# Latent and context attention of one layer merged into one stage, with GpSimd scaling the first softmax and VectorE mixing the two one unit later

**Profile.** One profiled execution on the slowest core, in us unless ns is written; L12 is line 12 of the kernel. 1 busy time (PEld: TensorE's weight loads), 2 busy tenths in 40 slices (PEclk: granted clock), 3 DMA queues, 4 the chain that ended last, 5 costly groups with the idle time before them and its releaser, 6 DMA issues. The chain is left out here.

```text
span 4133.4 us, 45791 instructions
## 1 busy us (share of the span) xinstructions
PE 3705.0 (90%) x18442; PEld 2960.2 (72%) x18442; DVE 2066.0 (50%) x3080; ACT 872.8 (21%) x1697; POOL 1419.3 (34%) x612
## 2 busy tenths in 40 slices
PE   7897889999989889968999888888999888888998
PEld 3773467888878688857878466767888566777887
DVE  5796443223456366673233377763133477753132
ACT  2214312100021333301100343511000243511001
POOL 2321043235553100015455222245445222334454
PEclk9998789999999999989999899999999899999999
DMA  4534212212222000012332221123322321213332
GB/s 163 162 124 174 77 41 75 64 53 65 67 57 82 29 1 1 38 53 76 97 95 72 74 71 46 39 74 87 97 88 70 85 57 46 62 52 97 97 92 72
DMA packets 400351, 306.80 MB, mean 74 GB/s; under 512 B 11228, under 2 KB 367782, under 8 KB 399559
## 3 DMA queue, kind: packets, MB, share of 16 engines
q1 hardware_dynamic: 398040, 303.37, 24.4%
q10 hardware_dynamic: 2095, 0.44, 0.1%
HBM read 297.48 MB, written 6.29 MB: 73 GB/s over the span
## 5 line engine op out<-in xcount | busy, mean ns | idle before, releaser
L410 POOL TENSOR_TENSOR low<-raw,high 128x1024 fp32r<-128x1024 f32 (+1 forms) x437 | 1064.7, 2438 | 1437.3 <-DVE high L331 1437.3
L470 PE MATMUL scores<-high 128*128 128x512 f32 (+1 forms) x2464 | 949.2, 385 | 109.0 <-POOL low L410 82.6
L470 PE MATMUL scores<-low,high 128*128 128x512 f32 (+1 forms) x2464 | 935.2, 380 | 0.0
L470 PE MATMUL scores<-high,low 128*128 128x512 f32 (+1 forms) x2464 | 933.4, 379 | 0.0
L331 DVE CAST high<-raw 128x1024 fp32r<-128x1024 f32 (+1 forms) x437 | 414.3, 949 | 691.0 <-PE scores L470 375.9
L470 PE MATMUL bank<-high 128*128 128x512 f32 (+1 forms) x1792 | 666.7, 372 | 36.8 <-POOL low L410 26.9
L470 PE MATMUL bank<-low,high 128*128 128x512 f32 (+1 forms) x1792 | 663.5, 370 | 0.0
L470 PE MATMUL bank<-high,low 128*128 128x512 f32 (+1 forms) x1792 | 662.5, 370 | 0.0
L470 PEld LDWEIGHTS scores<-high 128*128 128x128 f32 x2464 | 475.8, 193 | 211.2 <-POOL low L410 87.8
L470 PEld LDWEIGHTS scores<-high,low 128*128 128x128 f32 x2464 | 473.9, 192 | 88.5
L470 PEld LDWEIGHTS scores<-low,high 128*128 128x128 f32 x2464 | 475.8, 193 | 84.4 <-issue 0.5
(11 more groups left out here) (581 smaller groups left out, 4358.6 us busy)
## 6 DMA issues: line engine op xcount, KB each, us to landing
raw<-in_mlp_w SPq DMA_DIRECT2D x128, 512.0 KB, 4.0
raw<-in_w_in SPq DMA_DIRECT2D x76, 512.0 KB, 3.9
ring<-in_ada_w SPq DMA_DIRECT2D x32, 1024.0 KB, 7.3
raw<-in_w_gate SPq DMA_DIRECT2D x44, 512.0 KB, 4.0
raw<-in_w_up SPq DMA_DIRECT2D x44, 512.0 KB, 3.9
raw<-in_w_down SPq DMA_DIRECT2D x40, 512.0 KB, 3.5
mix<-in_ada_w SPq DMA_DIRECT2D x16, 1024.0 KB, 7.1
raw<-in_od_w_in SPq DMA_DIRECT2D x29, 512.0 KB, 3.9
```

The costliest lines, as they stand in the source:

```text
L410: pool.tensor_tensor(tile(low, u), tile(raw, u), tile(high, u).bitcast(F32), ALU.subtract)\
L470: mm = pe.matmul(out(p), stationary, moving, start=(k0 + k == 0 and i == 0), stop=(k0 + k == job.kc - 1 and i == len(pairs) - 1))
```

**Timings so far.**

| what | us |
| --- | --- |
| median of three runs | 4137.01 |
| the profiled execution, and its span | 4135.23, 4133.4 |
| first row maximum of the latent stage starts | 361.85 |
| turn of latent unit 0 ends | 376.3 |
| last store of the latent stage ends | 475.2 |
| first row maximum of the context stage starts | 476.6 |
| last store of the context stage ends | 519.8 |
| three context units in a row start at | 483.02, 488.20, 493.39 |
| GpSimd, a tensor_tensor of 128x512 (another stage, mean) | 1.43 |

**Computes.**

```python
for each head h, for (queries, keys) in ((latent 512, all 768), (context 256, context 256)):
    p1 = softmax(q1[h] @ k1[h].T * 64 ** -0.5)
    p2 = softmax(q2[h] @ k2[h].T * 64 ** -0.5)
    o[h] = (p1 - lam * p2) @ v[h]
```

**Change tried.** Latent and context units stand in one stage in the order L0 L1 C0 L2 L3 C1 ... L14 L15 C7, 24 in all. Banks 0 to 3 hold latent scores; both maps of a context unit go into bank 6, the second waiting for the first, and one reduction takes both maxima. Outputs and the modulation share bank 7, so each waits until the other's bank has been emptied. Turning the modulation's results moves into the steps of latent units 13 to 15, four results in each. GpSimd does the scaling of the first map, and VectorE's mix of unit s comes in step s+1, behind maximum(s+2) and invert(s+1). `weights(x)` has three buffers for each kind, as before. Removed lines that the listing above shows are marked by "...".

```diff
@@ -936,11 +936,6 @@
 class LaterModulation(Modulation):
...
     def take(self, act, n):
         act.wait_ge(self.multiplied, 2 * n + 2)
@@ -950,48 +945,42 @@
         for n in range(len(self.steps)):
             self.load(sp, n)
+    def wait_for_bank(self, pe, blocks):
+        n_units = len(self.steps)
+        if blocks:
+            pe.wait_ge(self.taken, min(blocks, n_units))
+        if blocks > n_units + 1:
+            pe.wait_ge(self.done, blocks - n_units - 1)
+    def units_of(self, u):
+        n = 4 * (u - len(self.steps) - 1)
+        return range(n, n + 4) if n >= 0 else range(0)
+    def outs(self):
+        return self.m.bank[self.banks[0]][:, 0:32].rearrange("p (i s) -> p i s", s=2)
     def tensor(self, pe, u):
         if u < len(self.steps):
             self.multiply(pe, u)
+        elif u > len(self.steps):
+            self.wait_for_bank(pe, u)
+            for n in self.units_of(u):
+                for i in range(4):
+                    mm = pe.matmul(self.outs()[:, 4 * (n % 4) + i, :], self.flat[:, n, i * P:(i + 1) * P], self.m.chosen,
+                                   start=True, stop=True)
+            mm.then_inc(self.turned, 1)
     def scalar(self, act, u):
         if u < len(self.steps):
             self.take(act, u)
     def vector(self, dve, u):
...
+        if u > len(self.steps):
+            layer, at = self.steps[0][0], slice(4 * self.units_of(u)[0], 4 * self.units_of(u)[-1] + 4)
+            bias = self.m.ada_b[:, layer, at].unsqueeze(2).broadcast_to([P, 16, 2])
+            dve.wait_ge(self.turned, u - len(self.steps))
+            dve.tensor_tensor(self.mods[layer][:, at, :], self.outs(), bias, ALU.add).then_inc(self.done, 1)
 class FilterSpectra:
@@ -1362,143 +1351,199 @@
                                                   in1=small.norm_g[:, 0, :], op0=ALU.add, op1=ALU.mult))
...
+class HeadUnit:
+    def __init__(self, m, latent, n):
+        self.latent, self.n = latent, n
+        self.blocks = (LAT if latent else CTX)[1] // P
+        self.h, self.b = divmod(n, self.blocks)
+        self.q0, self.qn = LAT if latent else CTX
+        self.k0, self.kn = (0, TA) if latent else CTX
+        if latent:
+            self.score_parts = [[(m.bank[2 * mp], 0, 512), (m.bank[2 * mp + 1][:, 0:TC], 512, TC)] for mp in range(2)]
+            self.scores = [m.score[:, mp * 1024:mp * 1024 + TA] for mp in range(2)]
+            self.turned = [(m.bank[4], 0, 4), (m.bank[5][:, 0:2 * P], 4, 2)]
+        else:
+            self.scores = [m.bank[6][:, mp * TC:(mp + 1) * TC] for mp in range(2)]
+            self.score_parts = [[(self.scores[mp], 0, TC)] for mp in range(2)]
+            self.turned = [(m.bank[5][:, 2 * P:4 * P], 0, 2)]
+        self.last = self.b == self.blocks - 1
+def diff_attention(nc, m, q, k, v, neg_lam, o, side):
     scale = 64 ** -0.5
...
+    units = []
+    for n in range(HEADS * T // P):
+        units.append(HeadUnit(m, True, n))
+        if n % 2:
+            units.append(HeadUnit(m, False, n // 2))
+    where = {(x.latent, x.n): s for s, x in enumerate(units)}
+    earlier = lambda x, n: where.get((x.latent, x.n - n))
+    heads = [(s + 2, x) for s, x in enumerate(units) if x.last]
+    due = lambda step: [x for at, x in heads if at == step or (step == len(units) and at > step)]
+    turn_of_output = {(x.latent, x.h): i + 1 for i, (_, x) in enumerate(heads)}
+    with buffers(nc, p_lat=[P, 3, 2, TA], p_ctx=[P, 3, 2, TC], pT_lat=[P, 2, NT, T], pT_ctx=[P, 2, TC // P, TC],
+                 mx=[P, 2, 2], nb=[P, 2, 2], den=[P, 2, 2], r=[P, 2, 2]) as \
+            (p_lat, p_ctx, pT_lat, pT_ctx, mx, nb, den, r), \
+            stage(nc, "scored", "maxed", "raised", "inverted", "weighed", "mixed", "turned", "copied", "summed",
+                  "stored", "chain", *side.SIGNALS) \
+            as (block, scored, maxed, raised, inverted, weighed, mixed, turned, copied, summed, stored, chain,
+                *side_signals):
+        side.with_signals(side_signals)
+        weights = lambda x: (p_lat if x.latent else p_ctx)[:, x.n % 3, :, :]
+        turned_weights = lambda x: (pT_lat if x.latent else pT_ctx)[:, x.h % 2, :, :]
+        @block.sync
+        def _(sp):
+            side.sync(sp)
         @block.tensor
         def _(pe):
...
+            def score(s):
+                x = units[s]
                 for mp in range(2):
...
+                    lo, same = 64 * mp, earlier(x, 1)
+                    if same is not None:
+                        pe.wait_ge(raised, 2 * same + (1 + mp if x.latent else 2))
+                    if mp and not x.latent:
+                        pe.wait_ge(scored, 2 * s + 1)
+                    for out, kk, n in x.score_parts[mp]:
+                        mm = pe.matmul(out, q[lo:lo + 64, x.h, x.q0 + x.b * P:x.q0 + (x.b + 1) * P],
+                                       k[lo:lo + 64, x.h, x.k0 + kk:x.k0 + kk + n], start=True, stop=True)
                     mm.then_inc(scored, 1)
...
+            def turn(s):
+                x = units[s]
+                pe.wait_ge(mixed, s + 1)
+                if s:
+                    pe.wait_ge(copied, 2 * s)
+                for bank, first, n in x.turned:
+                    for i in range(n):
+                        tr = pe.transpose(bank[:, i * P:(i + 1) * P],
+                                          weights(x)[:, 0, (first + i) * P:(first + i + 1) * P], m.ident[:, :])
                 tr.then_inc(turned, 1)
...
+            def output(x, n_side):
+                nth = turn_of_output[(x.latent, x.h)]
+                pe.wait_ge(copied, 2 * (where[(x.latent, x.n)] + 1))
+                if nth > 1:
+                    pe.wait_ge(stored, nth - 1)
+                side.wait_for_bank(pe, n_side)
+                for i in range(x.kn // P):
+                    mm = pe.matmul(m.bank[7][:, 0:x.qn], v[:, x.k0 // P + i, x.h * P:(x.h + 1) * P],
+                                   turned_weights(x)[:, i, 0:x.qn], start=(i == 0), stop=(i == x.kn // P - 1))
                 mm.then_inc(summed, 1)
             score(0)
...
+            for s in range(len(units) + 1):
+                if s + 1 < len(units):
+                    score(s + 1)
+                n_side = len([x for x in units[0:s] if x.latent])
+                if s < len(units):
+                    for x in due(s):
+                        output(x, n_side)
+                if s < len(units) and units[s].latent:
+                    n_stored = len([x for at, x in heads if at <= s])
+                    if n_stored:
+                        pe.wait_ge(stored, n_stored)
+                    side.tensor(pe, units[s].n)
+                if s >= 1:
+                    turn(s - 1)
+            for x in due(len(units)):
+                output(x, HEADS * T // P)
         @block.scalar
         def _(act):
...
+            def raise_(s):
+                x = units[s]
                 for mp in range(2):
...
+                    act.wait_ge(maxed, 2 * s + mp + 1)
+                    if x.n >= 3 and mp == 0:
+                        act.wait_ge(turned, earlier(x, 3) + 1)
+                    act.activation(weights(x)[:, mp, :], x.scores[mp], ACT.Exp, bias=nb[:, s % 2, mp:mp + 1],
+                                   scale=scale, accum_out=den[:, s % 2, mp:mp + 1]).then_inc(raised, 1)
+            def copy(s):
+                x = units[s]
+                if x.b == 0 and x.h >= 2:
+                    act.wait_ge(summed, turn_of_output[(x.latent, x.h - 2)])
+                act.wait_ge(turned, s + 1)
+                for bank, first, n in x.turned:
+                    act.activation(turned_weights(x)[:, first:first + n, x.b * P:(x.b + 1) * P],
+                                   bank[:, 0:n * P].rearrange("p (i q) -> p i q", q=P), ACT.Copy)\
+                        .then_inc(copied, 2 // len(x.turned))
+            def store(x):
+                act.wait_ge(summed, turn_of_output[(x.latent, x.h)])
+                act.activation(o[:, x.h, x.q0:x.q0 + x.qn], m.bank[7][:, 0:x.qn], ACT.Copy).then_inc(stored, 1)
             raise_(0)
...
+            for s in range(len(units) + 1):
+                if s + 1 < len(units):
+                    raise_(s + 1)
+                if s < len(units):
+                    for x in due(s):
+                        store(x)
+                if s >= 1:
+                    copy(s - 1)
+                if s < len(units) and units[s].latent:
+                    side.scalar(act, units[s].n)
+            for x in due(len(units)):
+                store(x)
         @block.vector
         def _(dve):
             step = Chain(dve, chain)
...
+            def maximum(s):
+                if not units[s].latent:
+                    both = m.bank[6][:, :].rearrange("p (mp n) -> p mp n", mp=2)
+                    dve.wait_ge(scored, 2 * s + 2)
+                    step(dve.tensor_reduce(mx[:, s % 2, :], both, AX.X, ALU.max))
```

(76 more changed lines are left out.)

**Effect.** Run time went up by 0.53%.

The changed kernel takes 4156.21 us (median of six runs, 4150.94 to 4161.60); the kernel before took 4136.42 us in the runs beside it. The ratio is 1.0053, with an interval of 1.0043 to 1.0063: 19.8 us slower. The profiled execution has a span of 4155.3 us.

A forecast was written before the change was run, and what follows sets the result against it. A TensorE–VectorE round trip was taken to bound the merged steps: 109 us, plus head 14.5, tail 12, outputs 16 and 7, modulation 4, gives 162.5, 4.6 more than before; with 8 for the clock, 4150 us (4128 to 4174).

The forecast's parts named there:

- The turn stands behind a mix that stands behind the maxima of the next score: Merged attention stage: a TensorE–VectorE round trip makes steps of 6.0, 5.0 and 4.6 us, 15.6 per three, 109 for seven.
- GpSimd has a whole step of room for the scaling: Scaling of the first map: moving it to GpSimd takes 0.62 us per latent unit off VectorE, with a step of room.
- TensorE's idling lets the clock fall, 8 us by judgement: Merged stage: TensorE idles some 3 us in one step of three, so the clock falls; 8 us added.
- Turning the modulation adds 4 us: Merged stage: turning the modulation's results was forecast to add 4 us to the sum.
- the tail: End of the merged stage, with two outputs after the last turn: about 12 us.
- The outputs and their stores add 16 and 7 us: Three latent outputs outgrow their steps and the modulation awaits their store, 16 us; three context outputs, held by their store, 7.
- The latent stage before is bound by TensorE's queue, with little idle time: Latent stage before the change: score, modulation product and turn follow closely on TensorE, and VectorE is not waited for.

**Why the prediction was right, and where it was off.**

The forecast was 4150 us, 13 us slower; the kernel became 19.8 us slower (4156.21 us). The main cause of the 19.8 us: the mix of a unit was put behind the maxima of a score that TensorE had just made, so TensorE's next turn waited for VectorE in ten of the 24 steps, 3.5 us in each of the seven that make a latent score and hold no part of the modulation. The change's trace has 27.9 us of waits of the turn for the mix, where there were 4.6. With the mix put back into its own step (VectorE scaling), and the stages still merged, 11.8 us came back (4144.43 us). In the two separate stages the later mix cost 8 us (4142.78 us). With half of the modulation moved into the context units' steps, where the merge's other waits are mostly gone, the later mix cost 27 us (4137.27 against 4110.18 us). The other 8 to 9 of the 19.8 us are a loss of the merge itself, told in the last point.

Point by point:

- *The turn stands behind a mix that stands behind the maxima of the next score.* Right in two of the three kinds of step. In a context unit's step the turn starts 0.05 us after the mix ends, 3.50 us after TensorE's last work; in the step behind it the turn waits 1.12 us for the context unit's mix. They were forecast at 6.0 and 5.0 us at full clock and took 6.55 and 5.81, with a half-clocked turn (1.54 us for 0.87) and score (2.47 for 1.57) in them. The third, forecast at 4.6, took 4.66, but not by a wait: there the turn followed the modulation's product at once, and the mix had ended 0.11 us before it. TensorE's own work was as long as the chain there, which the forecast had not reckoned with.
- *GpSimd has a whole step of room for the scaling.* Right: with the scaling moved to VectorE and the mix still late the time was 4158.10 us, no different. GpSimd took 2.65 us at the median for a latent unit, and VectorE waited for it once, 0.9 us. (The 1.43 us given ahead for a GpSimd operation of 128x512 is a mean with ten operations of 128x768 in it; the 30 of 128x512 took 1.29 us. Nothing in the sum rests on it.)
- *TensorE's idling lets the clock fall, 8 us by judgement.* Right in kind, a little too small in size. Three steps (two latent units and a context unit) took 17.0 us instead of 15.6; in seven such groups that is about 10 us. Three matmuls that nobody reads, put into the gap, brought the turn and the score back to 0.87 and 1.57 us and the kernel from 4156.21 to 4146.01 us, though in its trace the stage became only 5.6 us shorter. The Trainium skill, "TensorE: Matmul & The Clock Gate", section "Why this matters for your kernels", advises against longer idle gaps between bursts of matmuls, because after one the engine is back at the half clock; this trace agrees, with 1.54 us for the turn after 3.50 us of idling against 0.87 us with the gap filled. With the scaling on VectorE three of seven turns behind a gap of 3.7 us still took 0.87 to 0.93 us, and the slow matmuls came right after them.
- *Turning the modulation adds 4 us.* This is the step that was off. The three steps with it took 9.66, 7.28 and 10.86 us, about 11 us more than their like with a product in its place (6.56, 5.81 and 4.66), and the one step among them without it 7.91 us instead of 6.55, so the term was 12 us. The 32 matmul records of two columns in each (two records for a matmul of the program) took 4.45, 3.96 and 6.99 us, the turns behind the first and the last 1.52 us, and the granted clock was 0.50 in the 10 us from 500 and from 520. At full clock the same 32 took 3.73 us (in the merge with the modulation moved, granted clock 1.00), so half clock is in this miss too. With the tail (13.9 us from the last full step to the last store, forecast 12) it is most of what the sum missed: 179.0 us for the stage, against 162.5 at full clock and 170.5 with the judgement for the clock. The terms are off by about 8 us for the modulation, 2 for the clock and 2 for the tail, and 4 the other way for the outputs. The timeline of the changed kernel, then one row of the merge with the modulation moved:

```profile
496.32 4.45 PE L970 MATMUL bank<-params,flat 128*128 128x2 f32 x32 [1.33 <-ACT mix L1483]
500.63 1.52 PE L1427 MATMUL bank<-ident,p_lat 128*128 128x128 f32 x6
...
512.86 3.96 PE L970 MATMUL bank<-params,flat 128*128 128x2 f32 x32
...
519.76 6.99 PE L970 MATMUL bank<-params,flat 128*128 128x2 f32 x32
...
526.61 1.52 PE L1427 MATMUL bank<-ident,p_lat 128*128 128x128 f32 x6
```

```profile
463.43 3.73 PE L970 MATMUL bank<-params,flat 128*128 128x2 f32 x32
```

- *The outputs and their stores add 16 and 7 us.* Near, and a little too large: a step with a latent output took 10.75 us (401.65 to 412.40) where its like took 5.81, 4.9 more; the second was like it, and the third, which has no product of the modulation in it, took 8.94, 3.1 more: 13 us for three. One with a context output took 6.56 (412.40 to 418.96) instead of 4.66, 6 us for three.
- *The latent stage before is bound by TensorE's queue, with little idle time.* Only in part: in the trace before, TensorE waits ten times there for the modulation's weights, 11.5 us in all, and the DMA's share is about 1.0 in the 10 us windows from 370 to 400 and from 410 to 430. The sum does not use this.
- What the prediction did not see is that the merge has a loss of its own. With the mix in the same step the merge was still 9 us slower than two stages. In a context unit's step only a turn of 0.88 us lay between two scores that share their banks, and the second waited for the exponentials of the first (11.8 us in 8 waits). Moving half of the modulation into that step gave 34 us (4144.43 to 4110.18) and took this wait to 2.5 us. In the changed kernel this second wait is hidden under the wait for the mix, which would explain why taking the later mix away alone gave only 11.8 us.

That the order of the mix and the placement of the modulation are causes is shown: by putting the mix back, with GpSimd's part excluded by the scaling on VectorE, and by moving the modulation alone. How the 34 us divide among the shorter waits (for the exponentials, for the stores of the context outputs, for the weights), the higher clock and the turning of the modulation's results, which moved too, is read from two traces and was not tried one by one.

**What to carry to other kernels.**

Before an operation is moved one step later in an engine's queue, see what stands ahead of it there: if that needs something the consumer's engine makes in the same step, the move turns slack into a round trip, however much work it takes off the engine. When two stages are merged, look for the step that has the least work on the bound engine and put the loose work there; here this was worth 34 us, and the merge without it lost 9. And price an idle gap of TensorE with what runs after it at half clock, not only with its own length.

**What the runs showed that was not expected.**

GpSimd's scaling of 768 columns took 2.21 us in the first step of the changed kernel, when VectorE had no work on SBUF, and 2.92 when VectorE's mix of 768 columns ran at the same time. This is the timeline of the changed kernel:

```profile
370.76 2.21 POOL L1546 TENSOR_SCALAR p_lat<-p_lat,r 128x768 f32<-128x768 f32 x1 [12.54 <-DVE r L1521]
...
375.40 1.02 DVE L1527 SCALAR_TENSOR_TENSOR p_lat<-p_lat,r 128x768 f32<-128x768 f32 x1
375.57 2.92 POOL L1546 TENSOR_SCALAR p_lat<-p_lat,r 128x768 f32<-128x768 f32 x1 [2.61 <-DVE r L1521]
...
382.26 1.64 POOL L1546 TENSOR_SCALAR p_ctx<-p_ctx,r 128x256 f32<-128x256 f32 x1 [3.77 <-DVE r L1521]
```

In the second of these scalings the two overlap for 0.85 us, and it is 0.71 us longer. The third, of 256 columns, ran beside the mix of 768 columns at 382.09 and took 1.64 us. With the late mix put into the two separate stages, the first context unit's scaling had no mix beside it, as that run's timeline shows, and took 0.92 us, 0.72 less:

```profile
485.57 0.92 POOL L1519 TENSOR_SCALAR p<-p,r 128x256 f32<-128x256 f32 x1 [18.41 <-DVE r L1494]
```

The later ones of that stage, beside a mix of 256 columns, took 1.10 us, 0.18 more. VectorE's mix of 768 columns stayed at 1.02 us. It looks as if GpSimd stood still while VectorE's operation with two inputs ran; no run was made for this alone. The Trainium skill, "GPSIMD Engine Reference", section "Key points", says that the two engines share their way to SBUF and get in each other's way when VectorE reads two inputs; the trace agrees, and it was GpSimd that lost, 0.7 us beside a mix of 768 columns, which had started about 0.17 us before it. Here it cost nothing, since the scaling had the rest of a step to end in.
